# Three more weight chunks of the first expert loaded before the expert loop

## The edit

Three more buffers join the ring's four: `ahead_sil` lies over the buffers `sil` and `aa`, `ahead_y` over `y_hi` and `y_lo`, and `behind_hf` behind `hf`, in space that the second token buffer takes later. Chunks 4, 5 and 6 are loaded into them right after the first four. They are used for these three chunks alone; chunks 7 to 263 go round the ring, each into the buffer that follows. In a round's end the three are loaded again once the last scatter matmul is done, and the fifth of the six output stores waits for them. The first silu, which writes `sil`, waits until chunk 4 is split. The completion counts of the six output blocks are kept in two semaphores in place of six.

```diff
+    EARLY = 3
+    AHEAD0 = len(times)
+    times += [0] * EARLY
+    moe_slots, moe_turns, moe_before, uses, last_in = [], [], [], [0] * len(times), [None] * len(times)
+    for i in range(NR):
+        s = AHEAD0 + i - RAW if RAW <= i < RAW + EARLY else (ring + i - (0 if i < RAW else EARLY)) % RAW
+        moe_slots.append(s)
+        moe_turns.append(uses[s])
+        moe_before.append(last_in[s])
+        uses[s] += 1
+        last_in[s] = i
+    for i in range(RAW):
+        moe_before[i] = last_in[moe_slots[i]]
...
         def moe_raw(i):
-            return (MOE_RAW0 + i) % RAW
+            s = moe_slots[i]
+            if s < RAW:
+                return raw[:, s, :]
+            return (ahead_sil, ahead_y, behind_hf)[s - AHEAD0][:]
...
             def experts(rd):
-                for i in range(RAW, NR + RAW):
-                    expert_load(i % NR, rd * NR + (NSPLIT + i - RAW + 1))
+                for i in list(range(RAW + EARLY, NR)) + list(range(RAW)):
+                    sp.wait_ge(lo_ready.sem, rd * NR + (NSPLIT + moe_before[i] + 1))
+                    expert_load(i)
+                sp.wait_ge(sc_mm.sem, sc_mm.at(rd, NE * KD - 1))
+                for i in range(RAW, RAW + EARLY):
+                    expert_load(i)
 
             for i in range(RAW):
-                expert_load(i, None)
+                sp.wait_ge(ada_used.sem, NALL - RAW + i + 1)
+                expert_load(i)
+            for s_ in st_out:
+                sp.wait_ge(s_.sem, 16 * DEPTH)
+            sp.wait_ge(su_mm.sem, su_mm.at(DEPTH - 1, H - 1))
+            for i in range(RAW, RAW + EARLY):
+                expert_load(i)
...
                 if n < RAW:
-                    sp.wait_ge(raw_in[n].sem, rounds * (16 * NR // RAW) + 16 * (RAW_USES[n] + 1))
-                sp.wait_ge(out_done[n].sem, 1)
+                    sp.wait_ge(*expert_in(rounds, n))
+                elif n == RAW:
+                    for i in range(RAW, RAW + EARLY):
+                        sp.wait_ge(*expert_in(rounds, i))
+                if n in POOL_OUT:
+                    sp.wait_ge(pool_rows_done.sem, POOL_OUT.index(n) + 1)
+                else:
+                    sp.wait_ge(rows_done.sem, n - len(POOL_OUT) + 1)
...
                 n, w = NEB * e + b, EB[b][1]
                 if n >= 2:
                     act.wait_ge(ea_ready.sem, ea_ready.at(rd, n - 2))
+                if n == 0:
+                    act.wait_ge(lo_ready.sem, rd * NR + (NSPLIT + RAW + 1))
                 act.activation(sil2[:, b % 2, 0:w], bank[1 + b % 2][:, 0:w], ACT.Silu).then_inc(e_silu.sem, 1)
```

More of the change, by code:

```diff
@@ L147, in hybrid_trunk @@
         landed[key] = (s, 16 * times[s])
-    RAW_USES = times[:RAW]
-    MOE_RAW0 = ring
-    assert NR % SPL == 0 and NR % RAW == 0 and all(w % CW == 0 for _, w in EB)
+    EARLY = 3
[11 more added lines that the diff above has]
+        moe_before[i] = last_in[moe_slots[i]]
+    assert NR % SPL == 0 and all(w % CW == 0 for _, w in EB)
     with ExitStack() as ctx:
@@ L238, in hybrid_trunk @@
             G = sb("G", [P, NT, NE, P], F32R, c=c2)
+            with ExitStack() as cx:
+                ahead_y = sb("ahead_y", [P, SLOT], c=cx)
             y_hi = sb("y_hi", [P, D], F32R, c=c2)
             y_lo = sb("y_lo", [P, D], F32R, c=c2)
+            with ExitStack() as cx:
+                ahead_sil = sb("ahead_sil", [P, SLOT], c=cx)
             sil2 = sb("sil", [P, 2, 512], c=c2)
@@ L256, in hybrid_trunk @@
                 hf = sb("hf", [P, KD, T], c=c4)
+                behind_hf = sb("behind_hf", [P, SLOT], c=c4)
             with ExitStack() as c4:
@@ L286, in hybrid_trunk @@
         lt_exp = signal("lt_exp")
-        raw_in = [signal(f"raw_in{i}") for i in range(RAW + 2)]
+        raw_in = [signal(f"raw_in{i}") for i in range(AHEAD0 + EARLY)]
         hi_ready = signal("hi_ready")
@@ L412, in hybrid_trunk @@
         f_by_rs = signal("f_by_rs")
-        out_done = [signal(f"out_done{i}") for i in range(2 * NT)]
+        rows_done = signal("rows_done")
+        pool_rows_done = signal("pool_rows_done")
         outs = signal("outs")
@@ L450, in expert_source, with expert_part, expert_in @@
             return tiled((e_gate if kind == "gate" else e_up)[0, e])[:, k0:k0 + nk, c0:c0 + w]
+        def expert_part(slot, kind, b):
+            n = D if kind == "down" else EB[b][1]
+            return slot.rearrange("p (k n) -> p k n", n=n)
         def expert_slot(buf, s, kind, b):
-            n = D if kind == "down" else EB[b][1]
-            return buf[:, s, :].rearrange("p (k n) -> p k n", n=n)
+            return expert_part(buf[:, s, :], kind, b)
         def moe_raw(i):
-            return (MOE_RAW0 + i) % RAW
+            s = moe_slots[i]
+            if s < RAW:
+                return raw[:, s, :]
+            return (ahead_sil, ahead_y, behind_hf)[s - AHEAD0][:]
+        def expert_in(rd, i):
+            s = moe_slots[i]
+            return raw_in[s].sem, rd * (16 * uses[s]) + 16 * (times[s] + moe_turns[i] + 1)
         def raw_slot(s):
@@ L489, in _, with expert_load @@
                 load(*loads[n])
-            def expert_load(i, before_it):
+            def expert_load(i):
                 e, kind, b, part = MOE_ORDER[i]
[L494 to L499, removed]
-            def experts(rd):
-                for i in range(RAW, NR + RAW):
-                    expert_load(i % NR, rd * NR + (NSPLIT + i - RAW + 1))
-            for i in range(RAW):
-                expert_load(i, None)
+                sp.dma_start(expert_part(moe_raw(i), kind, b), expert_source(e, kind, b, part)).then_inc(raw_in[moe_slots[i]].sem, 16)
+            def experts(rd):
+                for i in list(range(RAW + EARLY, NR)) + list(range(RAW)):
[4 more added lines that the diff above has]
+                    expert_load(i)
+            for i in range(RAW):
+                sp.wait_ge(ada_used.sem, NALL - RAW + i + 1)
[5 more added lines that the diff above has]
+                expert_load(i)
             sp.wait_ge(rounds_ready.sem, 1)
@@ L630, in _ @@
                 pool.wait_ge(f_by_rs.sem, i + 1)
-                pool.tensor_tensor(xtok[0:nt, t, cols], xtok[0:nt, t, cols], ln_rows[0:nt, 1, cols], ALU.add).then_inc(out_done[n].sem, 1)
+                pool.tensor_tensor(xtok[0:nt, t, cols], xtok[0:nt, t, cols], ln_rows[0:nt, 1, cols], ALU.add).then_inc(pool_rows_done.sem, 1)
         def loaded(eng, key):
@@ L1506, in expert_hi @@
                 for i in range(first, upto + 1):
-                    s = moe_raw(i)
-                    act.wait_ge(raw_in[s].sem, rd * (16 * NR // RAW) + 16 * (RAW_USES[s] + i // RAW + 1))
+                    act.wait_ge(*expert_in(rd + i // NR, i % NR))
                     if i >= SPL:
                         act.wait_ge(w_used.sem, w_used.at(rd, i - SPL))
-                    act.activation(w_hi[:, (NSPLIT + i) % SPL, :], raw[:, s, :], ACT.Copy).then_inc(hi_ready.sem, 1)
+                    act.activation(w_hi[:, (NSPLIT + i) % SPL, :], moe_raw(i % NR), ACT.Copy).then_inc(hi_ready.sem, 1)
             act.wait_ge(crow_in.sem, 16 * 2)
@@ L1816, in expert_lo @@
                 for i in range(first, upto + 1):
-                    s, r = moe_raw(i), (NSPLIT + i) % SPL
+                    r = (NSPLIT + i) % SPL
                     dve.wait_ge(hi_ready.sem, rd * NR + (NSPLIT + i + 1))
-                    dve.tensor_tensor(w_lo[:, r, :], raw[:, s, :], w_hi[:, r, :].bitcast(F32),
+                    dve.tensor_tensor(w_lo[:, r, :], moe_raw(i % NR), w_hi[:, r, :].bitcast(F32),
                                       ALU.subtract).then_inc(lo_ready.sem, 1)
@@ L2515, in _ @@
                 dve.scalar_tensor_tensor(xtok[0:n, t, cols], xtok[0:n, t, cols], fmv[0:n, t, 3:4], ln_rows[0:n, 1, cols],
-                                         ALU.mult, ALU.add).then_inc(out_done[i].sem, 1)
+                                         ALU.mult, ALU.add).then_inc(rows_done.sem, 1)
 _INS = ['x_prompt', 'x_sample', 'state_hgrn', 'c_prompt', 'c_sample', 'w_ada', 'b_ada', 'w_in', 'w_out', 'a_ln_w', 'a_ln_b',
```

## The program it belongs to

```python
def moe_swiglu(h, w_router, e_gate, e_up, e_down):      # 8 experts, each of width 2816
    probs = jax.nn.softmax(jnp.einsum('btd,de->bte', h, w_router).astype(jnp.float32), axis=-1)
    top_v, top_i = lax.top_k(probs, TOP_K)              # TOP_K = 2
    top_v = top_v / jnp.sum(top_v, -1, keepdims=True)
    combine = jnp.sum(jax.nn.one_hot(top_i, N_EXPERTS, dtype=jnp.float32) * top_v[..., None], axis=-2)
    y = jnp.zeros_like(h)
    for e in range(N_EXPERTS):
        y = y + combine[..., e:e + 1].astype(h.dtype) * swiglu(h, e_gate[e], e_up[e], e_down[e])
    return y
```

## The kernel as it stood

| | |
|---|---|
| median of 3 runs | 1511.43 us (1508.42 to 1513.97) |
| the profiled execution: its time, its span | 1511.0 us, 1509.2 us |
| mean granted TensorE clock | 0.984 of full speed |
| TensorE busy (matmuls) | 1458.1 us, 97% of the span |
| VectorE busy, ScalarE busy | 1168.5 us, 908.6 us |
| moved by DMA | 416.21 MB, 276 GB/s over the span |
| one chunk of an expert, issue to landing | 5.2 to 5.3 us (median) |
| the first 4 expert chunks issued | from 655.7 us |
| first expert matmul | 688.6 us |

### Profiler output for the unedited kernel

One profiled execution on the slowest core, in us unless ns is written; L12 is line 12 of the kernel. 1 busy time (PEld: TensorE's weight loads), 2 busy tenths in 40 slices (PEclk: granted clock), 3 DMA queues, 4 the chain that ended last, 5 costly groups with the idle time before them and its releaser, 6 DMA issues.

```text
span 1509.2 us, 24798 instructions
## 1 busy us (share of the span) xinstructions
PE 1458.1 (97%) x9804; PEld 1271.8 (84%) x9804; DVE 1168.5 (77%) x1244; ACT 908.6 (60%) x867; POOL 46.3 (3%) x84
## 2 busy tenths in 40 slices
PE   5999999999999999999999999999999999999995
PEld 4899988999998998867888888888878888888884
DVE  1556786556668667859889889898898898988988
ACT  1646565323334665656777676776766766777774
POOL 2000110000000100010000000000000000000000
PEclk7999999999999999999999999999999999999998
DMA  9999467455445742547999999999999999999995
GB/s 329 355 310 338 136 205 262 127 167 167 140 139 188 239 133 64 171 141 255 353 350 352 334 362 337 342 356 333 353 342 333 363 336 341 355 344 365 349 369 194
DMA packets 217751, 416.21 MB, mean 276 GB/s; under 512 B 7919, under 2 KB 79769, under 8 KB 217638
## 3 DMA queue, kind: packets, MB, share of 16 engines
q1 hardware_dynamic: 214086, 402.31, 76.6%
q0 software_dynamic: 3552, 12.33, 2.7%
HBM read 407.80 MB, written 6.82 MB: 275 GB/s over the span
## 4 chain that ended last, share of the span: by engine, by line
PE 56%; DVE 3%; issue 1%; ACT 1%; DMA 0%; DVEq 0%; ACTq 0%
PE bank L702 16%; PE bank L704 16%; PE bank L703 16%; PE bank L1233 1%; PE bank L1271 1%; PE bank L705 1%; PE bank L707 1%; PE bank L706 1%; DVE w_lo L1819 1%; PE bank L1326 1%; PE bank L1327 1%; PE bank L849 0%; PE bank L1182 0%; DMA raw_ring<-in_e_gate_dram 0%; PE bank L1066 0%
## 5 line engine op out<-in xcount | busy, mean ns | idle before, releaser
L1819 DVE TENSOR_TENSOR w_lo<-raw_ring,w_hi 128x2048 fp32r<-128x2048 f32 x265 | 606.6, 2291 | 96.2 <-ACT w_hi L1511 95.6
L1511 ACT ACTIVATE w_hi<-raw_ring 128x2048 fp32r<-128x2048 f32 x266 | 510.5, 1919 | 230.0 <-PE bank L704 219.4
L702 PE MATMUL bank<-w_hi,xg_hi 128*128 128x512 f32 (+1 forms) x768 | 293.2, 382 | 1.2 <-DVE w_lo L1819 1.0
L704 PE MATMUL bank<-w_hi,xg_lo 128*128 128x512 f32 (+1 forms) x768 | 288.9, 376 | 0.0
L703 PE MATMUL bank<-w_lo,xg_hi 128*128 128x512 f32 (+1 forms) x768 | 288.8, 376 | 0.0
L705 PE MATMUL bank<-act_hi,w_hi 128*128 128x320 f32 x720 | 227.2, 316 | 6.2 <-DVE act_lo L1874 5.7
L706 PE MATMUL bank<-act_lo,w_hi 128*128 128x320 f32 x720 | 223.2, 310 | 0.0
L707 PE MATMUL bank<-act_hi,w_lo 128*128 128x320 f32 x720 | 223.1, 310 | 0.0
L1810 DVE TENSOR_TENSOR w_lo<-raw_ring,w_hi 128x2048 fp32r<-128x2048 f32 x65 | 148.6, 2288 | 69.0 <-ACT w_hi L1425 68.9
L704 PEld LDWEIGHTS bank<-w_hi,xg_lo 128*128 128x128 f32 x768 | 144.3, 188 | 29.2
L702 PEld LDWEIGHTS bank<-w_hi,xg_hi 128*128 128x128 f32 x768 | 144.4, 188 | 27.1 <-DVE w_lo L1819 1.4
(11 more groups left out here) (369 smaller groups left out, 1856.2 us busy)
## 6 DMA issues: line engine op xcount, KB each, us to landing
raw_ring<-in_e_gate_dram SPq DMA_DIRECT2D x90, 1024.0 KB, 5.2
raw_ring<-in_e_up_dram SPq DMA_DIRECT2D x90, 1024.0 KB, 5.3
raw_ring<-in_e_down_dram SPq DMA_DIRECT2D x88, 1024.0 KB, 5.3
raw_ring<-in_w_ada_dram SPq DMA_DIRECT2D x32, 1024.0 KB, 7.4
raw_ring<-in_w_in_dram SPq DMA_DIRECT2D x24, 1024.0 KB, 7.2
raw_ring<-in_w_ff_gate_dram SPq DMA_DIRECT2D x11, 1024.0 KB, 5.4
raw_ring<-in_w_ff_up_dram SPq DMA_DIRECT2D x11, 1024.0 KB, 5.2
raw_ring<-in_w_ff_down_dram SPq DMA_DIRECT2D x11, 1024.0 KB, 4.9
```

Source lines behind the costliest of these rows:

```text
L702: pe.matmul(out, xh, wh, start=start, stop=False)
L704: return pe.matmul(out, xl, wh, start=False, stop=stop)
L1511: act.activation(w_hi[:, (NSPLIT + i) % SPL, :], raw[:, s, :], ACT.Copy).then_inc(hi_ready.sem, 1)
L1819: dve.tensor_tensor(w_lo[:, r, :], raw[:, s, :], w_hi[:, r, :].bitcast(F32), ALU.subtract).then_inc(lo_ready.sem, 1)
```

## Timing with the edit

The kernel now needs 0.70% more time.

| | before | after |
|---|---|---|
| median (lowest to highest) | 1511.47 us (1508.42 to 1516.03) | 1522.33 us (1519.56 to 1527.20) |
| ratio, 95% interval | | 1.0070 [1.0052, 1.0088] |
| profiled execution: time, span | 1511.0, 1509.2 us | 1519.56, 1517.8 us |
| moved by DMA | 416.21 MB | 419.36 MB |

The kernel became 0.7% slower, about 11 us; the two profiled executions differ by 8.6 us. The profiled execution of the kernel after is the shortest of its six: three, of 1519.6 to 1521.6 us, show a mean granted TensorE clock of 0.986 to 0.989 of full speed, the other three, of 1523.0 to 1527.2 us, one of 0.979 to 0.982.

What follows compares the result with a forecast made beforehand. The prediction took TensorE to bound the experts, with the DMA engines close behind. It summed 1511.4 - 0.5 + 0.5 to 1511 us, no change, range 1505 to 1516 us.

Steps and rivals of the forecast that it cites:

- Against it stand two things: Costs set against the gain: the first silu's wait and the refill of three buffers; the sum adds 0.5 us.
- the silu's wait: First expert: the first silu waits for chunk 4's split, may hold ScalarE back about 1 us, off TensorE's path.
- the refill of the three buffers: After the last scatter matmul: 3 MB, about 11 us, landing near 1503 us; a store queued behind may lose about 1 us.
- TensorE sets the pace of the experts: Experts: TensorE busy all 100 us between 800 and 900 us, DMA share 0.99; transfers just in time, hardly ever late.
- TensorE's waits for split chunks: Experts: 1.0 us in two waits, the most the change can remove on TensorE's path; the sum takes off 0.5 us.
- The lead of three chunks: Experts: chunks 4 to 6 land early, only once; from chunk 11 each load again waits for the split four chunks earlier.
- the other way that the prediction named: Experts: if transfers set the pace, three early chunks save 9.1 us, giving 1502 us; faster by over 0.5% had chance 0.12.

## Review

### Why the prediction was wrong

The prediction was no change, 1511 us, and the kernel took 1522.33 us.

**What set the loss.** Weights go through a ring of four buffers, and a buffer is loaded again when the chunk in it is split into its high and low parts. Three chunks that go into buffers of their own leave 261 for the ring, so the ring ends one buffer further than before: chunk 0 of the next round shares its buffer with chunk 263, the last, in place of 260. At the end of each round the kernel loads the next round's first chunks ahead, even when no round follows, and ScalarE splits two of them before it copies the last expert's result (to `y_hi`). The reload went out at 1485.7 us in place of 1476.3, ScalarE stood 6.5 us waiting for it, and TensorE waited 7.4 us, where it had waited 0.8, for the result that was queued behind it: 6.65 of the 8.6 us by which the two traces differ. This is the main cause. With ScalarE's two splits moved behind that copy, VectorE's split of the next round's first chunk taken out of the end, and every load left as it is, the kernel took 1512.96 us; with the late reload alone put into the kernel before it took 1519.18 us, where the kernel before, in the same measurement, took 1511.08.

**The step that failed** was the list of what stands against the gain: "Against it stand two things", the silu's wait and the refill of the three buffers. It looked at the loads that the change adds and not at the order of those that it only shifts, so the later reload of the next round's first four chunks stood at nothing in the sum, without a reason, and all costs together at 0.5 us. By the traces the reload alone cost 6.65 us. The diff showed it: `moe_before[i] = last_in[moe_slots[i]]` for the first four chunks, where the old line had `i - RAW`, and 261 is not a multiple of four; the whole diff also takes out the kernel's assertion `NR % RAW == 0`, that the number of chunks is a multiple of the ring. No expert of the one round that runs needs these loads; ScalarE's program order made them a wait all the same.

**The silu's wait** (the first silu writes into the buffer of an early chunk and waits for its split) was put at 1 us "off TensorE's path". The size was right, 1.06 us, the place wrong: TensorE's first transpose, a matmul that needs what the silu leads to, waited 1.26 us where it had waited 0.22. From the first to the last transpose, nearly all of the experts, it was 778.6 us after as 778.5 before, so the delay was never made up. Two early chunks without that wait, and with the splits moved, took 1511.69 us, as before.

**What held.** TensorE sets the pace of the experts, and the early chunks bring nothing there: the 778 us between the first and the last transpose are the same within 0.7 us in the two kernels and the four variants that were run. TensorE's waits for split chunks, of which the prediction hoped to save 0.5 us, did not shrink: 1.0 us before, 1.1 us after. The lead of three chunks was given back at once. In the kernel after the DMA engines stand nearly idle for 10 us of the first expert, because the ring is full and its next load has to wait for a split: none goes out between 696.75 and 709.52 us (the columns are: stretch, length, TensorE busy, granted clock, DMA share, GB/s; TensorE's rows alone):

```profile
690.00:700.00 10.00, 9.78 (x43) 1.00 0.85 316
700.00:710.00 10.00, 8.74 (x40) 1.00 0.16 60
710.00:720.00 10.00, 10.00 (x46) 1.00 0.93 311
```

Before, the middle one of these stretches moved 343 GB/s:

```profile
700.00:710.00 10.00, 9.78 (x45) 1.00 0.94 343
```

And the other way that the prediction named, that the transfers set the pace and the kernel takes 1502 us, fell: with two early chunks, no wait of the silu and the splits behind `y_hi` the kernel took 1511.69 us, where two chunks would have saved 6 us.

**The refill of the three buffers** at the end was put at about 11 us, nearly hidden behind the normalisation, with about 1 us lost by a store. It took 10.5 us (first issue at 1501.1 us, the last landing 9.5 us after its issue at 1502.05), and from the first output store to the end both kernels take 7.0 us: hidden, with nothing lost by a store. With the splits moved behind `y_hi`, where the end had hardly moved, that last stretch took 7.2 us.

**What stays open.** The traces account for 8.6 us, of which 8.0 follow from the two waits and from the matmuls right behind the longer one, which ran at a granted clock of 0.50; the medians differ by 10.9 us, with an interval of 7.9 to 13.3 us by the ratio. A trace shows one execution, and where the other 2.3 us lie was not found. The 0.5 us by which the experts start later is no effect of the early loads that could be told from chance: the run with the late reload alone, which has none, started its experts as late, at 689.3 us, and the one with two early chunks and the splits where they were at 686.75 us, where the kernel before starts at 688.7.

### What to carry to other kernels

A change to a ring of buffers changes every load whose turn it shifts, above all where the count of turns stops being a multiple of the ring: work out who frees each buffer at both ends of the loop, not only where the new buffers are. A prefetch for a round that may not come is free only while it has landed when its engine gets to it; it belongs behind the engine's last work for the current round. And before loading earlier, look whether the engine that sets the pace has ever waited for a load: here it was 1.0 us in 800.

### What the runs showed of the hardware

A busy share of the DMA engines near 1 was not their limit. In the experts, between 800 and 900 us, the share is 0.99 at 345 GB/s; at their end, while the four reloads that went out between 1485.7 and 1488.2 us land, the same engines move 394 GB/s. Why the rate is higher there was not tested. The windows of the kernel after (stretch, length, then busy us of TensorE, its weight loads, VectorE, ScalarE, GpSimd; granted clock, DMA share, GB/s):

```profile
1488.00:1497.00 9.00, 1.71 (x8) 1.04 (x6) 3.06 (x3) 5.18 (x5) 0.00 (x0) 0.79 1.05 394
1497.00:1500.00 3.00, 2.87 (x11) 2.90 (x12) 2.60 (x8) 1.28 (x2) 0.00 (x0) 0.50 0.41 152
```

The Trainium skill, page "Perfetto Trace Analysis", section "Identifying the Most-Contended Engine", says that occupancy misleads for DMA, as there are 16 engines, and that HBM utilization is to be used instead. The trace agrees with the first half: 0.99 and 1.05 stand for 345 and 394 GB/s. For the second half the same page's section "Engine Utilization" gives 358 GB/s as a core's peak, and adds, under "Roofline", that on trn2 a core can pull more than that while it alone is active. The trace agrees: the 394 GB/s here are above it, so the 345 GB/s of the experts were further from a limit than the 358 alone would say.

The second row shows what a wait costs beyond itself. After the 7.4 us in which TensorE waited for the last expert's result its granted clock was 0.50, 1.2 in place of 2.4 GHz, and the pairs of matmuls behind it (the scatter, which brings that result to the places of its tokens) came every 0.53 us where they came every 0.29 us in the kernel before. VectorE, which reads each result, needs 0.52 us for one in either kernel, and by the two traces only 0.3 us of it reached the end.

Here an instruction of ScalarE stood behind one that waited, and that turned a late load into a late result: ScalarE was idle for 6.49 us ahead of the two splits, and TensorE had finished the last expert's last matmul by 1489.7 us, but `y_hi`, ScalarE's copy of that result, started only at 1495.53 us, as the second split ended. The Trainium skill, page "Perfetto Trace Analysis", section "Sequencer Loop", has each engine instruction wait in its engine's queue for its semaphores. The trace agrees with that, and shows besides that an instruction whose inputs were ready did not pass the ones that waited ahead of it.
